# Sparse attention of a decoder step: index products of two heads at once on the two halves of the rows

## The chip, the cores and the metric

The kernel runs on one core of a Trainium2 chip. The metric is the device time of one execution in microseconds; three runs of the kernel before gave 6071.93, 6077.05 and 6092.36, median 6077.05.

## The reference

One layer of a hybrid decoder: an RMS norm, one input projection, three groups of attention heads (A: dilated windows, B: sparse, C: cross attention into 256 memory tokens), gates, an output projection, a residual and a final norm, for a prompt of 4096 tokens and for 8 x 8 sampled tokens. The change lies in group B of the prompt:

```python
dots = jnp.einsum('nthd,nsd->ntsh', qi, ki) * IDX_DIM ** -0.5          # 8 index heads of 64
score = jnp.einsum('ntsh,nth->nts', jax.nn.relu(dots), wi) * IDX_HEADS ** -0.5
score = jnp.where(admissible[None], score, -jnp.inf)
_, sel = lax.top_k(score, topk)                                        # 256 keys a query
...
s = jnp.einsum('ntkgd,ntjkd->ntkgj', qg, kg) * HEAD_DIM ** -0.5        # 6 heads of 64, 2 key heads
p = jax.nn.softmax(s, axis=-1)
return jnp.einsum('ntkgj,ntjkd->ntkgd', p, vg)
```

All is float32. The index score of a query and a key is a sum over eight heads of a weight times the rectified product of the head's query with the one index key.

## The kernel before

Five stages follow one another, each a block of its own for all engines: projection of the tokens, window and cross attention, sparse attention of the prompt (`attend_sparse`), attention of the sampled tokens, output projection.

In `attend_sparse` a tile is 128 queries; there are 32. Tile t sees 128(t + 1) keys, cut into chunks of 512, the last of them narrower. The order of all work is written out by hand: `slots` lists, for each tile, pairs (n, g) of a head n (six a tile, counted through) and a chunk g, and each engine runs over the same list `in_order`, in its own queue, tied to the others by semaphores alone. In the slot (n, g) of tile t:

- TensorE turns the exponentials of chunk g of head n - 2 (`turn`, L1103), computes the scores of chunk g of head n (`scores`, L1077), then its share of the index products of tile t + 2 (`index`, L1086), and multiplies the chunk turned one slot ago with the values (`values`, L1113). In the last slot of a tile it also sums over the rows whose search failed (`count_undone`, L1092).
- VectorE takes the reciprocal of a finished head's sum (`inverse`, L1257), adds the selection's bias to the scores while it copies them out of PSUM (`biased`, L1242), adds its share of the rectified index products to the tile's index score X (`add_index`, L1274 for the first head, L1277 for the others), and does its part of the search for the 256th largest index score of tile t + 1 (`parts_here`: `centre`, `begin`, `count`, `mask`, `eight`, `take`, `bias`).
- ScalarE evicts the turned chunk (`pT_out`, L1153), scales the finished head's output when there is one (`out`, L1197; it needs `inverse`), takes the exponentials of head n - 1 (`exps`, L1145), rectifies index products (`relus`, L1162) and does its statistics and counts of the search (L1171, L1175, L1180, L1187).
- SyncE loads queries and index queries ahead and stores finished tiles.

An index product is one head h (0 to 7) by one chunk c: `index_items(t)` lists them, two chunks of each head after one another, and a slot takes an equal share of the list. The index query of a head is 64 high; `iq` holds it twice, on rows 0 to 63 and again on rows 64 to 127, as `ikT` holds the key, so that a product runs over all 128 rows and comes out doubled. `relus` takes the 2 out (`scale=0.5`). The rectified halves of a head lie in one row of `relu`, a ring of three rows of 1024; `add_index` takes a row when its second half is there.

Every matrix product in float32 appears in the trace as two MATMULs with a weight load (PEld) each; a transpose as one.

Scores, index products and the failure count share four PSUM banks `SC` in the order in which TensorE issues them (`ring`, `ring_users`); `bank(r)` waits until the user four places before has been copied out: for a score that is `s_biased` of VectorE, for an index product `relu_done` of ScalarE. `TP` (turned) and `OP` (outputs) have two banks each.

Window attention (L662) issues its products of two heads on rows 0 to 63 and rows 64 to 127, one after the other, into different banks. The sampled stage mixes products over 128 rows (L1698) and over 64 rows (L1706).

## Time and profile before

| | |
|---|---|
| median of three runs | 6077.05 us |
| the profiled execution: its own time | 6080.38 us |
| its span | 6078.4 us |
| sparse stage in it, first score product to the start of the last tile | 2202 to 5075 us |
| granted TensorE clock, mean | 0.962 |
| TensorE (PE) busy | 5649.1 us, 93% |
| VectorE (DVE) busy | 3305.4 us, 54% |
| ScalarE (ACT) busy | 2938.6 us, 48% |
| `index` L1086, MATMULs | 2272, busy 1086.6 us |
| `scores` L1077, MATMULs | 1728, busy 848.8 us |

The profile lists one execution. A line such as L1086 is a line of the kernel. A group of instructions has its count (x), its busy time, the mean length of one and the idle time of the engine just before, with what ended it. MATMULs are pipelined: one is listed until its modelled end, while the next has begun, so starts tell their rate better than lengths. The chain of waits that ended last lies wholly in the output projection and does not reach the sparse stage; since the stages follow one another, what the sparse stage loses or gains moves the stages behind it.

### The profile page before, as it was taken

The page shows a single profiled execution, that of the slowest core. Times are in us where ns is not written, and L with a number is a line of the kernel's source. Part 1 is how long each engine was busy: PE and PEld are TensorE (multiplying, and loading weights), DVE is VectorE, ACT ScalarE, POOL GpSimd, SP SyncE. Part 2 cuts the span into 40 slices and gives each one's busy share as a digit, 9 for nine tenths or more (in the row PEclk, how much of TensorE's full clock was granted, in tenths as well). Part 3 has the DMA queues.
Part 4 walks back from the last instruction along what each step waited for, and adds up shares of the span by engine and source line. Part 5 has one row for each costly group of instructions (what it writes and reads, how often), then busy time and mean ns, then how long its engine had stood idle before and what let it go on. Part 6 is the DMA issues. An engine that isn't in the chain of part 4 may idle for free. (4 is left out here: it accounts for less than half of the span.)

```text
span 6078.4 us, 78080 instructions
## 1 busy us (share of the span) xinstructions
PE 5649.1 (93%) x25717; PEld 3527.0 (58%) x25717; DVE 3305.4 (54%) x9525; ACT 2938.6 (48%) x5968; POOL 109.9 (2%) x190
## 2 busy tenths in 40 slices
PE   9999999999999967899899999999999999896998
PEld 4555555554799944555556566556666667443443
DVE  2111111111676757887778787777777764353554
ACT  1222222222566734566666666767767775221332
POOL 0000000000101100000000000000000000000000
PEclk9999999999999978899999999999999999698999
DMA  4111111111511131111000000000000000314443
GB/s 144 48 59 48 57 48 48 59 48 60 145 53 44 38 102 32 41 33 30 11 13 7 13 7 7 13 7 7 7 7 7 4 5 3 106 57 147 149 149 123
DMA packets 221321, 301.83 MB, mean 50 GB/s; under 512 B 38178, under 2 KB 176994, under 8 KB 220834
## 3 DMA queue, kind: packets, MB, share of 16 engines
q1 hardware_dynamic: 208594, 256.79, 13.4%
q0 software_dynamic: 12368, 40.71, 1.8%
q8 instruction: 170, 2.79, 0.2%
q14 instruction: 189, 1.55, 0.1%
HBM read 189.92 MB, written 120.08 MB: 51 GB/s over the span
## 5 line engine op out<-in xcount | busy, mean ns | idle before, releaser
L429 PE MATMUL t_zp<-t_w,t_xT 128*128 128x456 f32 (+1 forms) x3696 | 1410.8, 541 | 6.8 <-DVE t_w L363 6.1
L1086 PE MATMUL p_SC<-p_ikT,p_iq 128*128 128x512 f32 (+3 forms) x2272 | 1086.6, 584 | 168.2 <-DVE p_mc L1242 166.7
L1113 PEld LDWEIGHTS p_OP<-p_bv,p_PT 128*128 128x128 f32 x6336 | 857.5, 196 | 395.2 <-issue 333.3
L429 PEld LDWEIGHTS t_zp<-t_w,t_xT 128*128 128x128 f32 x3696 | 695.5, 190 | 662.1 <-issue 654.2
L1077 PE MATMUL p_SC<-p_bkT,p_bq 128*128 128x512 f32 (+3 forms) x1728 | 848.8, 574 | 20.3 <-DVE p_mc L1242 20.3
L1113 PE MATMUL p_OP<-p_bv,p_PT 128*128 128x65 f32 x6336 | 825.2, 272 | 16.9 <-ACT p_PT L1153 16.5
L1086 PEld LDWEIGHTS p_SC<-p_ikT,p_iq 128*128 128x128 f32 x2272 | 426.2, 196 | 706.7 <-issue 378.5
L1277 DVE SCALAR_TENSOR_TENSOR p_X<-p_relu,p_iw,p_X 128x1024 f32<-128x1024 f32 (+7 forms) x546 | 608.7, 1115 | 299.6 <-ACT p_relu L1162 293.8
L1162 ACT ACTIVATE p_relu<-p_SC 128x512 f32<-128x512 f32 (+3 forms) x1136 | 622.3, 567 | 297.3 <-PE p_SC L1086 272.8
L231 ACT ACTIVATE t_z<-t_zp,t_rstd 128x456 f32<-128x456 f32 (+1 forms) x231 | 146.6, 635 | 1131.2 <-PE t_zp L429 1131.2
L1242 DVE CUSTOM_DVE_ANT_0 p_S<-p_SC,p_bias 128x512 f32<-128x512 f32 (+3 forms) x864 | 552.6, 642 | 248.4 <-PE p_SC L1077 198.9
L1153 ACT ACTIVATE p_PT<-p_TP 128x512 f32<-128x512 f32 (+3 forms) x864 | 485.9, 563 | 332.7 <-PE p_TP L1103 330.4
L1103 PE MATMUL p_TP<-p_ident,p_S 128*128 128x128 f32 x3168 | 504.6, 279 | 47.8 <-ACT p_S L1145 47.7
L1145 ACT ACTIVATE p_S<-p_S,p_negm 128x1024 f32<-128x1024 f32 (+7 forms) x480 | 478.6, 997 | 13.3 <-DVE p_mjunk L1248 12.9
L2194 PE MATMUL f_zp<-f_w,f_mixT 128*128 128x512 f32 x1056 | 469.8, 604 | 0.0
L771 ACT ACTIVATE w_S<-w_S,w_o 128x256 f32<-128x256 f32 (+1 forms) x704 | 336.3, 478 | 196.6 <-DVE w_o L732 196.4
L1313 DVE TENSOR_SCALAR_CACHE_REDUCE p_Y<-p_X,p_col 128x1024 bf16<-128x1024 f32 (+6 forms) x354 | 425.8, 1203 | 0.6
L1103 PEld LDWEIGHTS p_TP<-p_ident,p_S 128*128 128x128 f32 x3168 | 390.7, 159 | 58.2 <-ACT p_S L1145 50.9
L349 DVE COPY t_qT<-t_tp 128x512 f32<-128x512 f32 (+1 forms) x132 | 80.7, 653 | 488.2 <-PE t_tp L419 488.2
L2194 PEld LDWEIGHTS f_zp<-f_w,f_mixT 128*128 128x128 f32 x1056 | 203.0, 195 | 244.3 <-issue 244.3
L1077 PEld LDWEIGHTS p_SC<-p_bkT,p_bq 128*128 128x128 f32 x1728 | 269.2, 196 | 24.4 <-DVE p_mc L1242 22.8
L732 DVE CUSTOM_DVE_ANT_0 w_S<-w_SC,w_band 128x256 f32<-128x256 f32 (+1 forms) x576 | 196.3, 390 | 153.3 <-PE w_SC L662 143.8
(254 smaller groups left out, 5144.2 us busy)
## 6 DMA issues: line engine op xcount, KB each, us to landing
scr_qkT<-t_qT SPq DMA_DIRECT2D x33, 960.0 KB, 3.7
scr_part<-w_o POOLq DMA_DIRECT2D x96, 198.0 KB, 2.3
f_part<-scr_part SPq DMA_DIRECT2D x32, 594.0 KB, 4.8
t_x<-in_x_prompt SPq DMA_DIRECT2D x32, 512.0 KB, 3.7
f_gate<-scr_gate SPq DMA_DIRECT2D x32, 512.0 KB, 7.3
f_x<-in_x_prompt SPq DMA_DIRECT2D x32, 512.0 KB, 3.4
out_y_p<-f_y POOLq DMA_DIRECT2D x32, 512.0 KB, 6.6
p_iq<-scr_qkT SPq DMA_DIRECT2D x120, 128.0 KB, 2.9
```

The costliest lines, as they stand in the source:

```text
L429: mm = pe.matmul(bank(u, p, c)[:, 0:n], xT[:, p, k, :], w[:, k, a:a + n], start=(k == 0), stop=(k == KD - 1))
L1077: pe.matmul(bank(ring["B", n, g])[:, 0:w], bq[:, t % 2, n % HEADS, :], bkT[:, 512 * g:512 * g + w], start=True, stop=True).then_inc(s_read ...
L1086: pe.matmul(bank(ring["I", t, k])[:, 0:w], iq[:, t % 2, h, :], ikT[:, 512 * c:512 * c + w], start=True, stop=True).then_inc(s_ready, 1)
L1103: mm = pe.transpose(TP[m % 2][:, b, :], S[:, n % 3, c0:c0 + P], ident[:, :])
L1113: mm = pe.matmul(OP[n % 2][:, 0:HD + 1], PT[:, m % 2, b, :], bv[:, 4 * g + b, s * (HD + 1):(s + 1) * (HD + 1)], start=(g == 0 and b == 0), ...
L1145: act.activation(S[:, n % 3, a:b], S[:, n % 3, a:b], ACT.Exp, scale=-1.0, bias=negm[:, p:p + 1])\
L1153: act.activation(PT[:, m % 2, 0:nb, :], TP[m % 2][:, 0:nb, :], ACT.Copy).then_inc(pT_ready, 1)
L1162: act.activation(relu[:, j % 3, 512 * (c % 2):512 * (c % 2) + w], SC[r % 4][:, 0:w], ACT.Relu, scale=0.5)\
L1242: dve.tensor_tensor_reduce(S[:, n % 3, cols], SC[r % 4][:, 0:w], bias[:, cols], -SCALE, -FAR, ALU.add, ALU.min, mc[:, p, g:g + 1]).then_in ...
L1277: dve.scalar_tensor_tensor(x, r, w, x, ALU.mult, ALU.add).then_inc(idx_added, 1)
L1313: passed_ = dve.tensor_scalar(G[:, a:a + w], X[:, t % 2, a:a + w], c(W + 1), None, ALU.is_gt, ALU.add, accum_out=c(CN + i) if n > 1 else c ...
L2194: mm = pe.matmul(zp[2 * p + i][:, :], mixT[:, p, k * P:(k + 1) * P], w[:, k, i * 512:(i + 1) * 512], start=(k == 0), stop=(k == KD - 1))
```

## The change

The index queries are laid out once: heads 2i on rows 0 to 63 and 2i + 1 on rows 64 to 127 of `iq[:, p, i, :]`, in one DMA. An item of the index list is now a pair of heads by a chunk: two products, each over its half of the rows, into a bank of its own (`IX[0]`, `IX[1]`). Each waits for the rectification of the pair before in the same bank. The scores (and the failure count) keep two of the four banks, in a ring of their own. ScalarE rectifies the two products without the scale; `relu` has four rows; `add_index` adds both heads of a pair when the second chunk is there. On ScalarE the scaling of a finished head's output moves from behind the eviction to the end of the slot.

```diff
     def index_items(t):
-        return [(h, big, c) for big in range((n_chunks(t) + 1) // 2) for h in range(8)
+        return [(i, big, c) for big in range((n_chunks(t) + 1) // 2) for i in range(4)
                 for c in range(2 * big, min(2 * big + 2, n_chunks(t)))]
...
-        iq, iw = sb("iq", [P, 2, 8, P]), sb("iw", [P, 2, 8])
+        iq, iw = sb("iq", [P, 2, 4, P]), sb("iw", [P, 2, 8])
...
-        relu = sb("relu", [P, 3, 1024])
+        relu = sb("relu", [P, 4, 1024])
...
-        SC = [ctx.enter_context(nc.psum_tensor(f"p_SC{i}", [P, 512], F32)) for i in range(4)]
+        SC = [ctx.enter_context(nc.psum_tensor(f"p_SC{i}", [P, 512], F32)) for i in range(2)]
+        IX = [ctx.enter_context(nc.psum_tensor(f"p_IX{i}", [P, 512], F32)) for i in range(2)]
...
             def index_queries(t):
                 p = t % 2
-                for a in range(2):
-                    for s in range(2):
-                        sp.dma_start(iq[a * HD:(a + 1) * HD, p, s:8:2, :],
-                                     qkT[t * P + s * HD:t * P + (s + 1) * HD, T_IQ * P:T_AQ * P]
-                                     .rearrange("p (s c) -> p s c", c=P)).then_inc(iq_in[p], 16)
+                sp.dma_start(iq[:, p, :, :], qkT[t * P:(t + 1) * P, T_IQ * P:T_AQ * P]
+                             .rearrange("p (s c) -> p s c", c=P)).then_inc(iq_in[p], 16)
...
-                    sp.wait_ge(s_ready, ring["I", t + 2, 8 * n_chunks(t + 2) - 1] + 1)
+                    sp.wait_ge(i_ready, first_item[t + 3])
                     sp.wait_ge(idx_added, first_sum[t + 3])
                     index_queries(t + 4)
...
             def bank(r):
-                if r >= 4:
-                    kind, count = ring_users[r - 4]
-                    pe.wait_ge({"B": s_biased, "I": relu_done, "U": told}[kind], count)
-                return SC[r % 4]
+                if r >= 2:
+                    kind, count = score_users[r - 2]
+                    pe.wait_ge({"B": s_biased, "U": told}[kind], count)
+                return SC[r % 2]
...
             def index(t, k):
-                h, big, c = index_items(t)[k]
+                i, big, c = index_items(t)[k]
...
-                pe.matmul(bank(ring["I", t, k])[:, 0:w], iq[:, t % 2, h, :], ikT[:, 512 * c:512 * c + w],
-                          start=True, stop=True).then_inc(s_ready, 1)
+                for s in range(2):
+                    if first_item[t] + 2 * k:
+                        pe.wait_ge(relu_done, first_item[t] + 2 * k + s - 1)
+                    half = slice(s * HD, (s + 1) * HD)
+                    pe.matmul(IX[s][:, 0:w], iq[half, t % 2, i, :], ikT[half, 512 * c:512 * c + w],
+                              start=True, stop=True).then_inc(i_ready, 1)
...
             def relus(t, k):
-                h, big, c = index_items(t)[k]
-                w, r = width(t, c), ring["I", t, k]
-                j = first_sum[t] + 8 * big + h
-                if j >= 3:
-                    act.wait_ge(idx_added, j - 2)
-                act.wait_ge(s_ready, r + 1)
-                act.activation(relu[:, j % 3, 512 * (c % 2):512 * (c % 2) + w], SC[r % 4][:, 0:w], ACT.Relu, scale=0.5)\
-                    .then_inc(relu_done, 1)
+                i, big, c = index_items(t)[k]
+                w = width(t, c)
+                for s in range(2):
+                    j = first_sum[t] + 8 * big + 2 * i + s
+                    if j >= 4:
+                        act.wait_ge(idx_added, j - 3)
+                    act.wait_ge(i_ready, first_item[t] + 2 * k + s + 1)
+                    act.activation(relu[:, j % 4, 512 * (c % 2):512 * (c % 2) + w], IX[s][:, 0:w], ACT.Relu)\
+                        .then_inc(relu_done, 1)
...
                 if turned_at(s):
                     pT_out(*turned_at(s))
-                out_if_last(turned_at(s - 2))
                 if 1 <= n <= NH and g % 2 == 0 and g < n_chunks(tile_of(n - 1)):
                     exps(n - 1, g // 2)
...
                         count(t, part[1], len(pieces(t)) - lent(t) + part[2])
+                out_if_last(turned_at(s - 2))
...
             def add_index(t, k):
-                h, big, cc = index_items(t)[k]
+                i, big, cc = index_items(t)[k]
                 if cc != min(2 * big + 1, n_chunks(t) - 1):
                     return
                 a, b = 1024 * big, min(1024 * (big + 1), P * (t + 1))
...
-                dve.wait_ge(relu_done, first_item[t] + k + 1)
...
+                x = X[:, t % 2, a:b]
+                dve.wait_ge(iq_in[t % 2], 32 * (t // 2))
+                for h in (2 * i, 2 * i + 1):
+                    j = first_sum[t] + 8 * big + h
+                    r, w = relu[:, j % 4, 0:b - a], iw[:, t % 2, h:h + 1]
+                    dve.wait_ge(relu_done, first_item[t] + 2 * k + h % 2 + 1)
+                    if h == 0:
+                        dve.scalar_tensor_tensor(x, r, w, ties[:, a:b], ALU.mult, ALU.add).then_inc(idx_added, 1)
+                    else:
+                        dve.wait_ge(idx_added, j)
+                        dve.scalar_tensor_tensor(x, r, w, x, ALU.mult, ALU.add).then_inc(idx_added, 1)
```

The rest of the diff gives the scores' uses of `ring` their new name `score_ring`, adds the semaphore `i_ready`, and adapts the counts that are waited for.

## Rows read from the trace of the kernel before

**Rows 1.** The page, part 1: busy time, share of the span and instructions of each engine.

```profile
PE 5649.1 (93%) x25717; PEld 3527.0 (58%) x25717; DVE 3305.4 (54%) x9525; ACT 2938.6 (48%) x5968; POOL 109.9 (2%) x190
```

**Rows 2.** Stretches: length; busy us (count) of PE, PEld, DVE, ACT, POOL; granted clock; DMA.

```profile
2245.00:2535.00 290.00, 217.77 (x912) 136.58 (x911) 228.06 (x795) 137.73 (x303) 0.00 (x0) 0.88 0.12 34
2535.00:2803.00 268.00, 240.14 (x1108) 154.76 (x1107) 216.55 (x676) 172.22 (x333) 0.00 (x0) 0.93 0.13 34
2803.00:3148.00 345.00, 312.69 (x1514) 200.99 (x1513) 267.86 (x758) 225.27 (x390) 0.00 (x0) 0.98 0.06 15
3148.00:3567.00 419.00, 391.07 (x1909) 250.97 (x1908) 332.26 (x869) 272.33 (x469) 0.00 (x0) 0.98 0.03 10
3567.00:4064.00 497.00, 470.61 (x2310) 304.02 (x2310) 376.81 (x937) 336.70 (x539) 0.00 (x0) 0.98 0.03 8
4064.00:4644.00 580.00, 547.91 (x2707) 354.01 (x2706) 420.10 (x1012) 403.74 (x653) 0.00 (x0) 0.99 0.03 7
4644.00:4962.00 318.00, 305.15 (x1510) 198.66 (x1509) 225.66 (x531) 223.78 (x346) 0.00 (x0) 0.98 0.02 6
```

**Rows 3.** Timeline of PE in tile 26: start us, us, group, count.

```profile
4485.64 1.02 PE L1077 MATMUL p_SC<-p_bkT,p_bq 128*128 128x512 f32 x2
4486.50 1.24 PE L1086 MATMUL p_SC<-p_ikT,p_iq 128*128 128x512 f32 x4
4487.58 0.67 PE L1113 MATMUL p_OP<-p_bv,p_PT 128*128 128x65 f32 x5
```

**Rows 4.** Timeline of PE, window stage: windows 1802.20 to 1802.30 and 1800 to 1806.

```profile
1802.26 0.61 PE L662 MATMUL w_SC<-w_keys,w_aq 64*128 64x256 f32 x2
...
1802.26 1.78 PE L662 MATMUL w_SC<-w_keys,w_aq 64*128 64x256 f32 x12
```

**Rows 5.** Timeline of PE in the sampled stage.

```profile
5328.82 1.05 PE L1706 MATMUL d_SC<-d_window,d_sel 64*48 64x512 f32 x2
5329.81 1.06 PE L1698 MATMUL d_SC<-d_kT,d_qa 128*48 128x512 f32 x2
5330.80 0.63 PE L1706 MATMUL d_SC<-d_window,d_sel 64*48 64x512 f32 x1
```

**Rows 6.** Groups by line and shape, PE, sparse stage: count, busy us, mean ns, idle before.

```profile
L1086 PE MATMUL p_SC<-p_ikT,p_iq 128*128 128x512 f32 x1920 | 994.0, 619 | 164.7 <-DVE p_mc L1242 163.2 <-ACT p_relu L1162 0.7
L1086 PE MATMUL p_SC<-p_ikT,p_iq 128*128 128x384 f32 x128 | 51.7, 496 | 3.5 <-DVE p_mc L1242 3.5
L1086 PE MATMUL p_SC<-p_ikT,p_iq 128*128 128x256 f32 x112 | 32.4, 386 | 0.0
L1086 PE MATMUL p_SC<-p_ikT,p_iq 128*128 128x128 f32 x112 | 20.8, 283 | 0.0
```

**Rows 7.** Waits, 2200 to 5000 us: who waited for whom, us, times, longest us.

```profile
ACT p_relu L1162 <- PE p_SC L1086: 272.8, 397, 35.9
PE p_SC L1086 <- DVE p_mc L1242: 166.7, 114, 5.5
PE p_TP L1103 <- ACT p_S L1145: 47.7, 16, 6.7
PEld p_OP L1113 <- ACT p_PT L1153: 42.2, 63, 4.8
PE p_SC L1077 <- DVE p_mc L1242: 20.3, 10, 3.6
```

**Rows 8.** Groups of instructions by line, whole span: columns as in rows 6.

```profile
L1162 ACT ACTIVATE p_relu<-p_SC 128x512 f32<-128x512 f32 (+3 forms) x1136 | 622.3, 567 | 297.3 <-PE p_SC L1086 272.8 <-DVE p_X L1277 9.5 <-DVE p_X L1274 1.8
L1277 DVE SCALAR_TENSOR_TENSOR p_X<-p_relu,p_iw,p_X 128x1024 f32<-128x1024 f32 (+7 forms) x546 | 608.7, 1115 | 299.6 <-ACT p_relu L1162 293.8 <-issue 1.0
L1242 DVE CUSTOM_DVE_ANT_0 p_S<-p_SC,p_bias 128x512 f32<-128x512 f32 (+3 forms) x864 | 552.6, 642 | 248.4 <-PE p_SC L1077 198.9 <-DVEq L1445 27.7 <-PE p_TP L1103 6.5
L1197 ACT ACTIVATE p_o<-p_OP,p_linv 128x64 f32<-128x64 f32 x192 | 60.1, 313 | 347.1 <-DVE p_linv L1257 346.3
```

**Rows 9.** The page, part 6: DMA issues, KB each, us to landing.

```profile
p_iq<-scr_qkT SPq DMA_DIRECT2D x120, 128.0 KB, 2.9
```

More of the change, by code:

```diff
@@ L913, in attend_sparse @@
                           + n + 1 + whole + 5 + SLOW_STEPS)
-    ring, ring_users = {}, []
+    score_ring, score_users = {}, []
     for n in range(NH + LOOK):
@@ L918, in attend_sparse @@
             if n < NH and g < n_chunks(tile_of(n)):
-                ring["B", n, g] = len(ring_users)
-                ring_users.append(("B", first_chunk[n] + g + 1))
-            for t, k in index_share(n, g):
-                ring["I", t, k] = len(ring_users)
-                ring_users.append(("I", first_item[t] + k + 1))
+                score_ring["B", n, g] = len(score_users)
+                score_users.append(("B", first_chunk[n] + g + 1))
             if asks_here(n, g):
                 t = n // HEADS + 1
-                ring["U", t] = len(ring_users)
-                ring_users.append(("U", t - 1))
+                score_ring["U", t] = len(score_users)
+                score_users.append(("U", t - 1))
     with ExitStack() as ctx:
@@ L971, in attend_sparse @@
         stored = [sem(f"stored{p}") for p in range(2)]
+        i_ready = sem("i_ready")
         s_ready, relu_done, idx_added, s_biased, max_ready = (
@@ L1048, in _ @@
                 if t + 2 < NT:
-                    sp.wait_ge(s_ready, ring["B", HEADS * t + 5, n_chunks(t) - 1] + 1)
+                    sp.wait_ge(s_ready, score_ring["B", HEADS * t + 5, n_chunks(t) - 1] + 1)
                     queries(t + 2)
@@ L1076, in scores @@
                 w = width(t, g)
-                pe.matmul(bank(ring["B", n, g])[:, 0:w], bq[:, t % 2, n % HEADS, :], bkT[:, 512 * g:512 * g + w],
+                pe.matmul(bank(score_ring["B", n, g])[:, 0:w], bq[:, t % 2, n % HEADS, :], bkT[:, 512 * g:512 * g + w],
                           start=True, stop=True).then_inc(s_ready, 1)
             def index(t, k):
-                h, big, c = index_items(t)[k]
+                i, big, c = index_items(t)[k]
                 if k == 0:
-                    pe.wait_ge(iq_in[t % 2], 80 * (t // 2))
+                    pe.wait_ge(iq_in[t % 2], 32 * (t // 2))
                     pe.wait_ge(keys_in[t // 8], KEYS_IN[t // 8])
                 w = width(t, c)
-                pe.matmul(bank(ring["I", t, k])[:, 0:w], iq[:, t % 2, h, :], ikT[:, 512 * c:512 * c + w],
-                          start=True, stop=True).then_inc(s_ready, 1)
+                for s in range(2):
[4 more added lines that the diff above has]
+                              start=True, stop=True).then_inc(i_ready, 1)
             def count_undone(t):
-                to = bank(ring["U", t])
+                to = bank(score_ring["U", t])
                 pe.wait_ge(asked, t - 1)
@@ L1236, in biased @@
                 t, p = tile_of(n), n % 2
-                w, r = width(t, g), ring["B", n, g]
+                w, r = width(t, g), score_ring["B", n, g]
                 if g == 0 and n >= 3:
@@ L1267, in add_index @@
                 a, b = 1024 * big, min(1024 * (big + 1), P * (t + 1))
-                j = first_sum[t] + 8 * big + h
-                x, r, w = X[:, t % 2, a:b], relu[:, j % 3, 0:b - a], iw[:, t % 2, h:h + 1]
-                if k == 0:
-                    dve.wait_ge(iq_in[t % 2], 80 * (t // 2))
-                dve.wait_ge(relu_done, first_item[t] + k + 1)
-                if h == 0:
-                    dve.scalar_tensor_tensor(x, r, w, ties[:, a:b], ALU.mult, ALU.add).then_inc(idx_added, 1)
-                else:
-                    dve.wait_ge(idx_added, j)
-                    dve.scalar_tensor_tensor(x, r, w, x, ALU.mult, ALU.add).then_inc(idx_added, 1)
+                x = X[:, t % 2, a:b]
[9 more added lines that the diff above has]
+                        dve.scalar_tensor_tensor(x, r, w, x, ALU.mult, ALU.add).then_inc(idx_added, 1)
             def centre(t):
@@ L1432, in finish @@
             def finish(t):
-                dve.wait_ge(s_ready, ring["U", t] + 1)
+                dve.wait_ge(s_ready, score_ring["U", t] + 1)
                 dve.sem_inc(passed, 1)
-                link(dve.tensor_copy(undone[:, :], SC[ring["U", t] % 4][0:1, 0:1]))
+                link(dve.tensor_copy(undone[:, :], SC[score_ring["U", t] % 2][0:1, 0:1]))
                 dve.sem_inc(told, 1)
```

2 lines of the change are left out of this document (1 added, 1 removed).

## The prediction

> **What bounds the kernel now.** The page's line of busy time comes first: PE is busy for 93% of the span, DVE for 54%, ACT for 48% [rows 1]. That is a mean over five stages that follow one another, so the second view is the table of stretches, cut where the sparse stage starts its query tiles 2, 8, 12, 16, 20, 24 and 28 [rows 2]. From tile 12 on (2803 to 4962 us) PE is busy for 2027 of 2159 us, DVE for 1623, ACT for 1462. Before 2535 us no engine is: PE 75%, DVE 79% of the stretch. So the late tiles hang on TensorE and the early ones on waits between engines. Third, the table of waits: what PE waits for is mostly the bank, that is the DVE's biasing of an earlier product (166.7 us at L1086), then the exponentials (47.7 us); ACT in turn waits 272.8 us for index products [rows 7], and the DVE 293.8 us for rectified rows [rows 8]. Reducing TensorE's work in the index products is therefore worth something in the late tiles, as long as the DVE does not take over.
>
> **The index products on TensorE.** A product of 512 columns is two MATMULs. In an undisturbed stretch the two of L1077 take 4486.50 - 4485.64 = 0.86 us, 0.43 each, and the four of L1086 behind them (two of 512, two of 128) 1.08 us, so 0.11 for one of 128 [rows 3]. Two heads now cost 4 x 0.43 = 1.72 us a 512-chunk, 4 x 0.32 = 1.29 a 384-chunk, 0.86 a 256-chunk and 0.44 a 128-chunk.
>
> After the change the two heads lie on rows 0 to 63 and 64 to 127. Half-row products run in the window stage: a window that ends at 1802.30 already has two of L662, so the second starts within 0.04 us of the first, and both are over after 0.61. Twelve of them are over after 1.78 us: five further steps of two in 1.17 us, 0.234 a step of 256 columns [rows 4], where the columns alone would take 0.215. I take a step of two as the larger of 0.234 us and 0.43 us per 512 columns.
>
> Going over to half rows and back is new in this stage. The sampled stage alternates two half-row MATMULs of 512 columns with two full ones: 5328.82, 5329.81, 5330.80, that is 0.99 us for two where the stream takes 0.86 [rows 5]. Each change of rows so costs 0.13 us, 0.26 a pair, since biased scores and values on either side use all rows. The Trainium skill ("TensorEngine Tiling (Array Packing)", Tiling Modes) speaks against the change here: switching the tiling mode drains TensorE. It gives no price; the trace agrees, with the 0.13 us. Without a drain the sum below would be 568 x 0.26 = 148 us better.
>
> A pair then costs 2 steps and 0.26: 1.12 us at 512, 0.90 at 384, 0.73 at 256 and at 128. The by-shape rows give the counts, four MATMULs to a pair: 480 pairs of 512, 32 of 384, 28 of 256, 28 of 128 [rows 6]. The gain is 480 x 0.60 + 32 x 0.39 + 28 x 0.13 - 28 x 0.29 = 288 + 12.5 + 3.6 - 8.1 = 296 us of TensorE's time. By the stretches of rows 2 (a tile carries the index of the tile two ahead) this is about 20, 27, 37, 47, 56, 66 and 38 us; 6 more lie before 2245.
>
> **What of it reaches the end.** PE would be busy for 198, 213, 276, 345, 415, 482 and 268 us; DVE's work stays. The share DVE/PE, now 1.05, 0.90, 0.86, 0.85, 0.80, 0.77, 0.74, becomes 1.15, 1.02, 0.97, 0.96, 0.91, 0.87, 0.84. How far a stretch exceeds PE's work follows that share in rows 2: 1.33, 1.12, 1.10, 1.07, 1.06, 1.06, 1.04. I read the new stretches off this list. At 0.97 and 0.96 I choose 1.14, just above the 1.12 at 0.90 and well under the line to 1.33, as the first stretch's tiles are short and full of small dependent steps: 314 and 393 us for 345 and 419. At 0.91, 0.87 and 0.84 I take 1.12, 1.105 and 1.07: 464, 533 and 287 us for 497, 580 and 318. For tiles 8 to 11 DVE leads: 217 x 1.19 = 258 for 268. Tiles below 8 gain nothing. What the clock loses in waits is in these ratios (granted 0.88 and 0.93 in the first two stretches, 0.98 or 0.99 after). Sum: 31 + 26 + 33 + 47 + 31 + 10 = 178 us, six tenths of TensorE's gain.
>
> **The rings.** Scores now take turns on two banks of their own, so a score waits for the biasing two slots back, where with four shared banks a product often waited for that of the slot before. That can give back at most the 187 us that PE waits for it (166.7 and 20.3) [rows 7]. The index banks have no spare: the next pair waits until ACT has rectified the last. ACT needs 2 x 0.57 us for the two [rows 8]. Between two pairs PE has the values, the transposes and the scores of a slot: 8 x 0.11 + 4 x 0.11 + 0.86 = 2.2 us, taking 0.11 for each short MATMUL as above. This hides the 1.14 us, provided that ACT is there; if that cover is gone, 1.14 us a pair (568 x 1.14 = 648 us) is the upper end, 0 the lower. I take 0 net for the two rings, as the 397 waits of ACT for index products show ACT ahead of PE.
>
> **Scaling at the slot's end.** ACT stands 347.1 us before the 192 scalings, waiting for the DVE's reciprocal [rows 8]; behind it in its queue were the slot's exponentials, rectifications and counts, which PE's transposes and index products and DVE's sums wait for. Now only the next slot's eviction of transposes stands behind it. At best this ends PE's 47.7 us for the exponentials, at worst it adds as much again to the 42.2 us (weight loads) that PE waits for evictions [rows 7]. I take a quarter of 47.7: 12 us of gain.
>
> **DVE.** The same 624 sums of 1.1 us, but two in one slot and none in others; a slot with two holds 2.2 us plus 0.64 of biasing [rows 8]. Queued behind them is the next slot's biasing, which PE's second next score waits for; rival 3 is the price of that. The added wait on the queries' load before each pair is not shown; the nearest DVE row, 0.64 us [rows 8], x 312 = 200 us would be the upper end, on an engine with 536 us idle in the late tiles, nothing the lower; I take nothing, since the load landed two tiles before. The four relu rows cover two pairs, as three covered three heads; ACT waits 11.3 us for them now (9.5 + 1.8 [rows 8]), no cost taken. Query loads become one DMA in place of four (120 now, 2.9 us to landing) [rows 9]; SP issues them at the same point, two tiles ahead, so nothing; uncovered, 30 x 2.9 = 87 us. Dropping the scale of 0.5 changes no instruction count.
>
> **Sum.** The profiled execution took 6080.4 us (span 6078.4), 3.3 above the median of 6077.05. 6080 - 178 - 12 = 5890, by the median's scale 5887.
>
> **Rivals.**
> 1. TensorE remains the bound everywhere from tile 12 on and the bank waits go with the ring: (2027 - 243) x 1.045 = 1864 for 2159, and 0 to 15 early: about 5775. For it: DVE would still idle; against: DVE/PE near 1 never went with under 1.1.
> 2. The halves don't fully overlap. The kernel issues both MATMULs of one head before those of the other; if TensorE started them strictly so, only the second of one head and the first of the other would run side by side. That is three steps in place of two: 3 x 0.43 + 0.26 = 1.55 us at 512, a gain of 0.17 x 480 + 0.06 x 32 - 0.10 x 28 - 0.52 x 28 = 66 us of TensorE's time, of which six tenths, 40, arrive: 6037. The Trainium skill ("TensorE: Matmul & The Clock Gate", Part 3) has MATMULs strictly in order, by which it would be so; the trace of the window stage disagrees, with two started at once and six steps for twelve [rows 4]. For it: in the window stage no wait stands between the two, here one does.
> 3. The DVE becomes the bound with its idle time unchanged: its sums in twos make it late for the biasing, and a score waits two slots. The late stretches keep their 2159 us: 6060 to 6077. For: 293.8 us of its waits are for rectified rows that come no earlier; against: 21 to 29% of idle time there [rows 2].
> 4. Slower: the single pair of index banks. Place: the index product of slot s + 1, held until ACT has rectified slot s, while ACT sits in a statistic, a count or the wait for the reciprocal. It decides from 296 / 568 = 0.52 us a pair on; at 0.75 us it costs 426 - 296 = 130 us: 6207. For: no slack in the ring, and 347.1 us of reciprocal waits that only move; against: ACT ahead in 397 of 1136 rectifications.
>
> **Chances.** Forecast 0.62 (own range 5800 to 5985), rival 1 0.08, rival 2 0.06, rival 3 0.11, rival 4 0.13. 0.3%, 18 us, is about what can be told from no change. Rival 3 splits 4 to 7 over that line: faster 0.62 + 0.08 + 0.06 + 0.04 = 0.80, same 0.07, slower 0.13. The range leaves rival 4 out above and most of rival 1 below: 5785 to 6065.
>
> **What would show it.** Index MATMULs 64 rows high, starting in twos 0.43 us apart at 512 columns, 0.13 us lost on each side; PE's busy time down by some 300 us, idle time up by 100 to 150; PE waiting for ACT at the index line under 0.2 us a pair, for the DVE at the scores less than now; DVE at 83 to 87% of the late stretches. PE waits for rectifications over 300 us in all, or starts of single half-row MATMULs, prove it wrong.

## The result, and the profile after

The changed kernel takes 5998.33 us (median of four runs, 5994.40 to 6005.83) where the kernel before, beside it, takes 6079.19. The ratio is 0.9868 [95% interval 0.9856 to 0.9881]: 81 us faster, where 190 were forecast. The sign and the wide range (5785 to 6065) held; the size and the forecast's own range (5800 to 5985) did not, and no rival's number fits either.

All of it lies in the sparse stage. It is measured here from its first MATMUL's start to its last one's end, which are the two ends of a stretch. (The sampled stage behind it lasts 234 to 240 us in the profiled executions of e1, e4, e5, e7, e9, e11 and e15 and 271 to 274 us in all others, so the experiments are compared by the length of the sparse stage and not by their whole times.) Each such length comes from one execution. Executions of one kernel differ by some 20 us (the kernel before mostly took 6069 to 6092), so no difference under 20 us is taken as shown here. Columns as in [rows 2]; the kernel before, then the changed one:

```profile
2189.20:5198.00 3008.80, 2754.82 (x13588) 1802.98 (x13588) 2213.38 (x6073) 1938.86 (x3295) 0.00 (x0) 0.96 0.06 16
```

```profile
2186.70:5111.10 2924.40, 2651.25 (x13588) 1602.48 (x13588) 2215.96 (x6073) 1901.88 (x3295) 0.00 (x0) 0.93 0.05 14
```

The stage is 84 us shorter, PE is busy for 104 us less in place of some 300, its idle time grows by 19 us in place of 100 to 150, and the granted clock is lower. The stretches that answer to [rows 2], cut where the changed kernel starts the same tiles:

```profile
2238.00:2518.00 280.00, 221.02 (x912) 124.15 (x912) 228.28 (x790) 139.28 (x303) 0.00 (x0) 0.79 0.11 29
2518.00:2779.00 261.00, 234.47 (x1110) 138.11 (x1110) 216.56 (x679) 168.62 (x333) 0.00 (x0) 0.90 0.12 31
2779.00:3120.00 341.00, 304.28 (x1510) 177.15 (x1509) 268.70 (x758) 221.33 (x391) 0.00 (x0) 0.93 0.04 13
3120.00:3531.00 411.00, 375.22 (x1909) 221.54 (x1908) 331.32 (x867) 266.51 (x469) 0.00 (x0) 0.94 0.03 7
3531.00:3999.00 468.00, 440.01 (x2310) 260.09 (x2309) 377.66 (x938) 326.18 (x538) 0.00 (x0) 0.97 0.02 7
3999.00:4560.00 561.00, 518.52 (x2710) 306.36 (x2709) 420.08 (x1012) 393.72 (x653) 0.00 (x0) 0.96 0.02 6
4560.00:4869.00 309.00, 289.63 (x1511) 174.72 (x1510) 225.73 (x531) 219.41 (x346) 0.00 (x0) 0.95 0.02 5
```

They gain 10, 7, 4, 8, 29, 19 and 9 us, where 0, 10, 31, 26, 33, 47 and 31 were forecast: most is missing in tiles 12 to 19 and 24 to 29. The clock fell in every stretch, from 0.88 to 0.79 in the first and from 0.98 to 0.95 in the last. VectorE is busy for 78% of the late stretches, where 83 to 87% were forecast.

What one pair costs shows in single MATMULs of tile 26, two pairs six microseconds apart (timeline of PE in the changed kernel, narrow windows; start us, us, group, count, idle time before):

```profile
4269.12 0.59 PE L1073 MATMUL p_SC<-p_bkT,p_bq 128*128 128x512 f32 x1
4269.64 0.70 PE L1087 MATMUL p_IX<-p_ikT,p_iq 64*128 64x512 f32 x2
4270.18 0.59 PE L1087 MATMUL p_IX<-p_ikT,p_iq 64*128 64x512 f32 x2
4270.70 0.32 PE L1114 MATMUL p_OP<-p_bv,p_PT 128*128 128x65 f32 x1
...
4274.29 0.69 PE L1087 MATMUL p_IX<-p_ikT,p_iq 64*128 64x512 f32 x1 [1.18 <-ACT p_relu L1164]
4274.78 1.12 PE L1087 MATMUL p_IX<-p_ikT,p_iq 64*128 64x512 f32 x3
4275.31 0.59 PE L1087 MATMUL p_IX<-p_ikT,p_iq 64*128 64x512 f32 x1
4275.83 0.32 PE L1114 MATMUL p_OP<-p_bv,p_PT 128*128 128x65 f32 x1
```

The first pair found its banks free: its MATMULs start in twos, 0.53 us apart in place of the 0.43 taken, and the last two lead the values by 0.52. With 0.09 us lost on entry (0.52 from the last score MATMUL, whose 512 columns stream in 0.43) and 0.05 behind the first value (the second starts 0.16 later, not 0.11), it costs 1.20 us, not 1.12. The second pair waited for ScalarE (its x3 are the MATMULs after the first; the row below is the last of them). The banks are rectified one after the other, so the halves ran 0.49 us apart, and the pair took 1.54 us from its first start to the values in place of 1.06. Of the 476 pairs of 512 columns that stand alone in a slot, 99 ran apart like this. That is one of the prediction's signs of being wrong: starts of single half-row MATMULs.

Waits from 2200 to 5000 us in the changed kernel, against [rows 7] (us, times, longest):

```profile
ACT p_relu L1164 <- PE p_IX L1087: 258.6, 297, 2.4
PEld p_IX L1087 <- ACT p_relu L1164: 202.4, 223, 5.6
ACT p_o L1199 <- DVE p_linv L1259: 189.2, 74, 6.8
PE p_SC L1073 <- DVE p_mc L1244: 92.7, 55, 4.6
PE p_IX L1087 <- ACT p_relu L1164: 73.4, 77, 4.8
PE p_OP L1114 <- ACT p_o L1199: 31.2, 10, 6.8
PE p_TP L1104 <- ACT p_S L1146: 24.1, 15, 3.5
PE p_SC L1073 <- DVEq L1440: 23.5, 20, 2.8
```

The 166.7 us that PE waited at the index products for the biasing are gone. In their place it waits at the scores (92.7 against 20.3), for rectifications (73.4; its weight loads 202.4), for the late scalings (31.2 against 0.5) and for VectorE's copy of the failure count (23.5), which now holds one of only two score banks. The last two stand in none of the prediction's steps.

Where rectifications come late, ScalarE's own queue tells why (timeline of ACT, the same tile):

```profile
4273.65 1.07 ACT L1164 ACTIVATE p_relu<-p_IX 128x512 f32<-128x512 f32 x2
4274.61 3.29 ACT L1177 ACTIVATE p_Y<-p_X,p_col 128x3584 bf16<-128x3584 f32 x1
...
4279.59 1.10 ACT L1164 ACTIVATE p_relu<-p_IX 128x512 f32<-128x512 f32 x2
```

And PE beside it:

```profile
4277.22 1.02 PE L1073 MATMUL p_SC<-p_bkT,p_bq 128*128 128x512 f32 x2
4280.26 1.18 PE L1087 MATMUL p_IX<-p_ikT,p_iq 64*128 64x512 f32 x3 [2.02 <-ACT p_relu L1164]
```

A statistic over a whole row of X takes 3.29 us. Behind it ScalarE still has a scaling, the eviction of the turned chunk and exponentials. The next pair's two rectifications run only at 4279.59, and TensorE, done with the scores by 4278.2, starts its next pair at 4280.26.

### The profile page after: what moved, and what is told of

The parts are those of the page before. It is cut to its first block and busy times, and to the rows that moved or that the text cites. A ratio compares the mean times of both kernels' runs of the same rounds, so it can differ in the third digit from the quotient of the medians.

```text
span 5992.8 us, 78065 instructions
## 1 busy us (share of the span) xinstructions
PE 5545.8 (93%) x25717; PEld 3325.7 (55%) x25717; DVE 3308.4 (55%) x9525; ACT 2902.1 (48%) x5968; POOL 110.3 (2%) x190
## 5 line engine op out<-in xcount | busy, mean ns | idle before, releaser
L1114 PEld LDWEIGHTS p_OP<-p_bv,p_PT 128*128 128x128 f32 x6336 | 837.7, 200 | 607.5 <-issue 476.1
L1073 PE MATMUL p_SC<-p_bkT,p_bq 128*128 128x512 f32 (+3 forms) x1728 | 898.2, 603 | 117.0 <-DVE p_mc L1244 92.7
L1114 PE MATMUL p_OP<-p_bv,p_PT 128*128 128x65 f32 x6336 | 902.9, 286 | 56.1 <-ACT p_o L1199 31.2
L1087 PE MATMUL p_IX<-p_ikT,p_iq 64*128 64x512 f32 (+3 forms) x2272 | 701.2, 650 | 74.0 <-ACT p_relu L1164 73.4
L1164 ACT ACTIVATE p_relu<-p_IX 128x512 f32<-128x512 f32 (+3 forms) x1136 | 581.5, 566 | 269.8 <-PE p_IX L1087 258.6
L1104 PE MATMUL p_TP<-p_ident,p_S 128*128 128x128 f32 x3168 | 520.8, 285 | 24.7 <-ACT p_S L1146 24.1
L1087 PEld LDWEIGHTS p_IX<-p_ikT,p_iq 64*128 64x128 f32 x2272 | 217.6, 197 | 512.2 <-issue 305.7
```

Source lines behind the costliest of these rows:

```text
L1073: pe.matmul(bank(score_ring["B", n, g])[:, 0:w], bq[:, t % 2, n % HEADS, :], bkT[:, 512 * g:512 * g + w], start=True, stop=True).then_inc( ...
L1087: pe.matmul(IX[s][:, 0:w], iq[half, t % 2, i, :], ikT[half, 512 * c:512 * c + w], start=True, stop=True).then_inc(i_ready, 1)
L1104: mm = pe.transpose(TP[m % 2][:, b, :], S[:, n % 3, c0:c0 + P], ident[:, :])
L1114: mm = pe.matmul(OP[n % 2][:, 0:HD + 1], PT[:, m % 2, b, :], bv[:, 4 * g + b, s * (HD + 1):(s + 1) * (HD + 1)], start=(g == 0 and b == 0), ...
L1164: act.activation(relu[:, j % 4, 512 * (c % 2):512 * (c % 2) + w], IX[s][:, 0:w], ACT.Relu)\
```

## The experiments

Lengths are those of the sparse stage, from the row shown with each run (columns as in [rows 2]). Behind the row stand the run's median time and its ratio to the kernel before, with the 95% interval. Cuts in the code are marked with three dots.

### Which edit brings what

**e3**: the kernel before with the move of the scaling alone.

```diff
                 if turned_at(s):
                     pT_out(*turned_at(s))
-                out_if_last(turned_at(s - 2))
...
                         count(t, part[1], len(pieces(t)) - lent(t) + part[2])
+                out_if_last(turned_at(s - 2))
```

> The kernel before with nothing but the scaling moved to the end of the slot. Theory A: TensorE waited 48 us for exponentials, of which a part goes, and values wait for the scaling in the first tiles: minus 0 to 30 us, 6050 to 6080. Theory C: 5990 to 6030.

```profile
2188.10:5145.80 2957.70, 2732.62 (x13588) 1790.81 (x13588) 2207.14 (x6073) 1952.24 (x3295) 0.00 (x0) 0.97 0.06 16
```

```profile
PE p_TP L1103 <- ACT p_S L1145: 5.3, 4, 2.4
```

6027.22 us, 0.9922 [0.9895, 0.9948], in theory C's range. The move alone brings 51 us of the stage; 12 were taken. The second row is a wait of e3 from 2200 to 5000 us: of the 47.7 us that TensorE waited for exponentials [rows 7], 42 are gone.

**e2**: the changed kernel with the same edit reversed.

> The changed kernel with the scaling of a finished head back behind the eviction. Theory A: rectifications wait behind the reciprocal again and the index banks have no spare, so TensorE's wait for them grows: plus 30 to 80 us, 6030 to 6080. Theory C: it loses most of the gain, 6060 or more. Rival (the late scaling is worth nothing, values wait for it as much as the others did): within 15 us of 5998.

```profile
2189.10:5216.20 3027.10, 2698.25 (x13588) 1642.66 (x13588) 2220.38 (x6073) 1901.31 (x3295) 0.00 (x0) 0.91 0.05 13
```

```profile
ACT p_o L1199 <- DVE p_linv L1259: 405.6, 137, 9.8
PE p_IX L1087 <- ACT p_relu L1164: 164.0, 105, 8.4
```

6066.59 us, 0.9995 [0.9973, 1.0018]: without the late scaling the change gains nothing (its stage is 18 us longer than before, no more than two executions differ by). The second view (waits of e2, 2200 to 5000 us) says where it goes: ScalarE stands 405.6 us before scalings with the rectifications behind it, and TensorE's waits for these rise from 73.4 to 164.0 us. Within the change the move is worth 103 us.

**e1**: the changed kernel, each product over all rows again.

```diff
...
-                    half = slice(s * HD, (s + 1) * HD)
-                    pe.matmul(IX[s][:, 0:w], iq[half, t % 2, i, :], ikT[half, 512 * c:512 * c + w],
+                    pe.matmul(IX[s][:, 0:w], iq[:, t % 2, 2 * i + s, :], ikT[:, 512 * c:512 * c + w],
...
```

The queries are then held twice and loaded in four DMAs, and the scale of 0.5 returns. e1, and e8, e12 and e14 below, also keep X in two tensors and do without the scratch tensor `mjunk`; no run tries that alone.

> The changed kernel with its banks, pairs, relu rows and late scaling, but each index product over all 128 rows again (queries and keys held twice, factor 0.5 in the rectification). Theory A (the halves gain 274 us of TensorE's time, counted from the starts of MATMULs; waits for the other engines and the slower clock behind them take 190 back): TensorE has 274 us more to do, waits and low clock shrink by part of it, 6070 to 6160 us. Theory B (half-row MATMULs are themselves what keeps the clock low): the time at 1.2 GHz in the sparse stage falls from 410 us to the 208 us of before, and the time lies at 6050 to 6090. Theory C (the gain is that of the banks and of the late scaling, the halves give nothing): 5990 to 6020.

```profile
2189.00:5164.00 2975.00, 2744.51 (x13588) 1798.77 (x13588) 2217.50 (x6073) 1936.70 (x3295) 0.00 (x0) 0.97 0.06 16
```

6047.83 us, 0.9956 [0.9929, 0.9983], just under theory B's range and in neither of the others. The time at 1.2 GHz (a granted clock of 0.5), worked out from the granted clock of the two stages, falls from 412 to 173 us, as B has it; that does not part the halves' own effect from that of waits. So 51 (scaling) - 17 (rings, pairs, sums in twos: 2975.0 against e3's 2957.7) + 51 (halves: 2924.4) make the 84; the 17 alone would not be told from nothing. The halves bring 51 of some 260 us that they take off TensorE.

### VectorE's sums

**e5**: the changed kernel, both sums of a pair one slot later, still together; **e4**: only the second head's.

First e5's edit, then e4's:

```diff
+                for t, k in index_share(*in_order[s - 1]) if place[n, g][0] else []:
+                    add_index(t, k)
                 for t, k in index_share(n, g):
-                    add_index(t, k)
+                    if place[n, g][0] == place[n, g][1] - 1:
+                        add_index(t, k)
```

```diff
-            def add_index(t, k):
+            def add_index(t, k, which):
...
-                for h in (2 * i, 2 * i + 1):
+                for h in (2 * i + which,):
...
+                for t, k in index_share(*in_order[s - 1]) if place[n, g][0] else []:
+                    add_index(t, k, 1)
                 for t, k in index_share(n, g):
-                    add_index(t, k)
+                    add_index(t, k, 0)
+                    if place[n, g][0] == place[n, g][1] - 1:
+                        add_index(t, k, 1)
```

(The last lines of either add in a tile's last slot what would be left over.)

> The changed kernel with both sums of a pair put off to the next slot of the tile, still two in one slot. The sparse stage, from its first to its last MATMUL, lasts 3009 us before, 2924 in the changed kernel, 2860 with the sums in two slots. Theory A (two sums in one slot make VectorE late for the next biasing): as in the changed kernel, 2900 to 2940 us. Rival D (the gain was that VectorE no longer stands before the rectification of its own slot): 2850 to 2880.

> The changed kernel with the sum of a pair's second head put off to the next slot of the tile, so that VectorE has at most one sum of this kind and its biasing in a slot where it had two. Theory A with the lump as the cause of TensorE's 146 us before score products: this wait falls to 70 to 110 us, the low clock with it, 5935 to 5975 us. Rival (two banks for scores are the cause, the lump is not): wait and time as in the changed kernel, 5985 to 6010.

```profile
2189.20:5059.40 2870.20, 2616.80 (x13588) 1583.08 (x13588) 2206.55 (x6073) 1900.88 (x3295) 0.00 (x0) 0.94 0.05 14
```

```profile
2188.50:5048.30 2859.80, 2618.22 (x13588) 1587.91 (x13588) 2196.67 (x6073) 1902.42 (x3295) 0.00 (x0) 0.94 0.05 14
```

Waits of TensorE at the scores, e5 and e4, 2200 to 5000 us:

```profile
PE p_SC L1073 <- DVE p_mc L1244: 53.2, 45, 3.0
PE p_SC L1073 <- DVE p_mc L1244: 53.1, 40, 3.2
```

Waits of VectorE before sums in the same time, the changed kernel and e4 ("issue" means that the profile names no releaser):

```profile
DVE p_X L1280 <- issue: 110.2, 111, 4.5
DVE p_X L1280 <- issue: 87.5, 90, 4.0
```

5908.49 us, 0.9723 [0.9706, 0.9739], and 5891.57 us, 0.972 [0.9669, 0.9771]: 54 and 65 us off the stage, which tells neither from the other. TensorE's waits at the scores for the biasing fall from 92.7 to some 53 us in both. e5 keeps the two sums together, so their lump does not cost that much by itself. It takes away the time that VectorE stood before sums in the pair's own slot until ScalarE had rectified, with the next biasing behind it. Together with the sums at L1277, before which the profile names ScalarE, this idle time is 150 us in the changed kernel and 7 in e5. But e4 keeps 124 of the 150 us, splits the lump, and gains as much. Either edit lets VectorE reach the next biasing sooner; how the cost splits between the wait and the lump is not shown. e4's stage is 149 us shorter than that of the kernel before.

**e12**: the kernel before with late scaling, four rows and a head's sum one slot later.

> The kernel before with the scaling at the slot's end (alone: sparse stage 2957.7 us), four rows in the ring of rectified heads, and a head's sum one slot later; the index products over all rows in the four shared banks as before. Theory A (VectorE that waits in its slot for rectified rows, with the next biasing behind, holds up the kernel before too): 25 to 70 us, a stage of 2885 to 2935. Theory B (with four shared banks and one sum at a time that wait was off the path; only the pair's two sums and the two score banks put it there): within 15 us, a stage of 2943 to 2973.

```profile
2189.40:5102.80 2913.40, 2720.54 (x13588) 1787.15 (x13588) 2192.70 (x6073) 1948.29 (x3295) 0.00 (x0) 0.97 0.06 16
```

5987.07 us, 0.9827 [0.9788, 0.9865]: 44 us under e3, in theory A's range. The wait before the sums held up the kernel before as well (the fourth row, which came with it, was not tried alone). Without any halves its stage comes out as short as the change's.

**e8**: e4 with products over all rows.

> The changed kernel with the second head's sum one slot later (as in the run where only the second sum was deferred, sparse stage 2859.8 us), but each index product runs over all 128 rows again (queries held twice, scale 0.5). It leaves TensorE some 260 us more to do. Theory A (TensorE is the bound once VectorE no longer stands in its own slot): the halves are worth more here than the 51 us they are worth with both sums at once (2975.0 against 2924.4): 90 to 160 us, so a sparse stage of 2950 to 3020. Theory B (what the halves free is lost in the index banks of single depth whatever the sums do): again 40 to 60, a stage of 2900 to 2920.

```profile
2188.30:5130.30 2942.00, 2736.95 (x13588) 1795.29 (x13588) 2200.09 (x6073) 1939.92 (x3295) 0.00 (x0) 0.97 0.06 16
```

6014.18 us, 0.9877 [0.9842, 0.9912]. With the sums deferred the halves are worth 82 us, just under theory A's 90 to 160 and well over B's 40 to 60. e8 is 29 us longer than e12. The two differ in the banks, in the pairs, and in that e8 still adds a pair's first head in its own slot, so what the banks cost over all rows is not shown.

### The banks

**e9**: e4 with four banks shared in the order of issue, a pair taking two of them. **e10**: the changed kernel with the failure count in the second index bank. **e11**: e4, the count there, and the scaling early in tiles 0 to 3.

> The kernel with the two sums in two slots (2860 us in the sparse stage), and the four banks shared again by scores and index products in the order of issue, a pair taking two. Theory A (130 us of waits at the index products come from a pair of banks without a spare): these fall to 40 to 80, waits for the biasing rise by up to 40; stage 2800 to 2850, time 20 to 60 us less. Rival (the ring of four ties TensorE to the slot before as it did, and costs as much): 2850 to 2900.

> The changed kernel with the failure count in the second index bank in place of one of the two score banks; nothing else. Theory A (the count holds one of only two score banks at a tile's end, and the scores behind it wait for VectorE's copy): TensorE's waits of the scores for that copy, 23.5 us in the changed kernel with 29.2 us of weight loads, go, and the sparse stage shortens by 15 to 45 us, from 2924 to 2880 to 2910. Theory B (VectorE reaches the next biasing no earlier, so the wait only moves to the next score's bank): less than 10 us, a stage of 2915 to 2930.

> The changed kernel with three edits together: the second head's sum one slot later, the failure count in the second index bank, and the scaling of a finished head right behind the eviction in tiles 0 to 3 and at the slot's end from tile 4 on (in the first tiles TensorE's values wait for the late scaling, 31 us). If the three add up: 65 for the sum, 15 to 30 for the count, 10 to 25 for the first tiles, a sparse stage of 2800 to 2840. If the count's wait only moves, 2835 to 2860, the stage of the deferred sum alone less the first tiles. Above 2865 one of the edits costs what another gives.

```profile
2190.20:5123.40 2933.20, 2617.86 (x13588) 1582.77 (x13588) 2200.51 (x6073) 1907.71 (x3295) 0.00 (x0) 0.92 0.05 14
```

```profile
PE p_SC L1092 <- DVE p_mc L1249: 212.7, 133, 7.6
```

5971.19 us, 0.9823 [0.9807, 0.984]. In a shared ring (first e9's stage, then the largest of PE's waits) the halves wait 212.7 us for the biasing, and the stage is 73 us longer than e4's, above both ranges: for a pair of halves the banks of their own are worth that much.

```profile
2189.70:5120.80 2931.10, 2666.09 (x13588) 1617.03 (x13588) 2215.49 (x6073) 1902.20 (x3295) 0.00 (x0) 0.92 0.05 14
```

```profile
PE p_IX L1091 <- ACT p_relu L1162: 23.0, 28, 1.2
```

e10: 5996.57 us, 0.9861 [0.9833, 0.9888], no gain. The scores' wait for the copy is gone, but the count itself now waits 23.0 us for the rectification of its bank: the wait moved, as theory B had it, to a place that it did not name.

```profile
2187.10:5057.50 2870.40, 2623.41 (x13588) 1588.42 (x13588) 2196.50 (x6073) 1900.54 (x3295) 0.00 (x0) 0.93 0.05 14
```

e11: 5940.93 us, 0.977 [0.9747, 0.9793], a stage of 11 us more than e4's, so nothing adds up. It missed every gain expected: the values' 31 us for the scalings go (against the changed kernel), but from 2190 to 2520 us TensorE's waits for exponentials rise from 0.7 to 28.7 us.

### The load of the other engines

**e6** and **e7**: the kernel before and the changed one with most of the search left out on both engines. **e13** and **e14**: e4 and e8 so lightened. **e15** and **e16**: the changed kernel, lightened on ScalarE or on VectorE alone. For example (e15):

```diff
...
-                    act.activation(G[:, 0:L], X[:, t % 2, 0:L], ACT.Copy, accum_out=col[:, SUM:SUM + 1])\
+                    act.activation(G[:, 0:32], X[:, t % 2, 0:32], ACT.Copy, accum_out=col[:, SUM:SUM + 1])\
...
```

> The kernel before with the search's counts, statistics, mask and maximum over 32 columns a piece (the selection is then another one, and the fallback never runs), so that VectorE and ScalarE are far from full. Theory A (TensorE streams for 2637 us in this stage and loses the rest by waits): the stage falls from 3009 to 2680 to 2780 us, low clock under 100 us.

> The changed kernel with the same lightening. Theory A (the halves save 274 us of TensorE's time net of the changes of rows; the slow clock follows waits): the stage is 220 to 290 us shorter than in the lightened kernel before, and the time at low clock falls from 410 us to under 200. Theory B (half-row MATMULs themselves keep the clock low): low clock stays above 300 us and the stage is less than 200 us shorter.

```profile
2188.90:4935.50 2746.60, 2664.32 (x13588) 1775.52 (x13588) 1753.07 (x6073) 1656.30 (x3295) 0.00 (x0) 0.99 0.06 17
```

```profile
2188.20:4792.20 2604.00, 2490.53 (x13588) 1521.22 (x13588) 1748.21 (x6073) 1597.71 (x3295) 0.00 (x0) 0.97 0.06 15
```

e6 takes 5814.63 us, 0.9569 [0.955, 0.9588], e7 5655.81, 0.9308 [0.928, 0.9335]. The change as a whole is then worth 143 us of the stage, in place of 84. That is less than theory A's 220 to 290, as theory B had it; but the time at 1.2 GHz, some 159 us by e7's granted clock, is under 200, as theory A had it.

> The changed kernel with the second head's sum one slot later and with most of the search's work left out on both engines: its statistics and counts and VectorE's counts, mask and maxima run over 32 columns in place of up to 1024 (or a whole row), so the selection is another one. To be compared with the next run, the same over all 128 rows. Theory A (VectorE's and ScalarE's work beside TensorE is what keeps the freed time from the end): the halves are worth 180 to 250 us here, near TensorE's own saving of 257; a sparse stage of 2540 to 2590. Theory B (the two index banks without a spare, filled again only once ScalarE has rectified, hold it whatever the other engines' load): 80 to 140, a stage of 2590 to 2630.

> The run before with each index product over all 128 rows again (queries held twice, scale 0.5); the same work of the search left out. Both theories: TensorE is the bound, sparse stage 2720 to 2800, as the kernel before with the same work left out took 2746.6. Theory A: 180 to 250 us more than the run before; theory B: 80 to 140 more.

```profile
2189.30:4731.20 2541.90, 2454.62 (x13588) 1503.35 (x13588) 1735.62 (x6073) 1601.89 (x3295) 0.00 (x0) 0.98 0.06 16
```

```profile
2188.00:4904.80 2716.80, 2655.59 (x13588) 1774.88 (x13588) 1741.54 (x6073) 1659.65 (x3295) 0.00 (x0) 0.99 0.07 18
```

5613.85 us, 0.9249 [0.9208, 0.9289], and 5782.54 us, 0.9514 [0.9458, 0.957]. The halves are worth 175 us here against 82 under the full load: between the two theories' ranges, next to A's, and e13's stage lies in A's. Of the some 257 us that the halves take off TensorE, 175 were missing in e4 (257 - 82); the work beside TensorE so accounts for 93 of them (175 - 82).

> The changed kernel with the search's statistics and counts on ScalarE alone cut to 32 columns (the selection is another one; some 380 us of ScalarE's work gone, VectorE's untouched). With both engines cut the sparse stage was 2604.0 in place of 2924.4, 320 us less. If ScalarE's queue is what TensorE's index products, transposes and values wait for: 150 to 250 of the 320, a stage of 2675 to 2775, and TensorE's waits for rectifications under 100 us. If VectorE is what stands in the way: 30 to 110, a stage of 2815 to 2895.

> The changed kernel with the search's counts, mask and maxima on VectorE alone cut to 32 columns (the selection is another one; some 500 us of VectorE's work gone, ScalarE's untouched). If VectorE is what stands in the way: 180 to 280 of the 320 us that both cuts gave, a stage of 2645 to 2745, and TensorE's waits for the biasing under 50 us. If ScalarE's queue is: 40 to 130, a stage of 2795 to 2885.

```profile
2189.30:4957.30 2768.00, 2569.20 (x13588) 1557.29 (x13588) 2211.20 (x6073) 1595.90 (x3295) 0.00 (x0) 0.95 0.05 14
```

```profile
2189.40:4966.50 2777.10, 2587.25 (x13588) 1574.14 (x13588) 1750.69 (x6073) 1902.63 (x3295) 0.00 (x0) 0.94 0.05 14
```

5806.3 us, 0.9568 [0.9526, 0.961], and 5847.01 us, 0.9617 [0.9556, 0.9677]. e15 lies in the range for ScalarE's queue, e16 between its two ranges. Neither engine is "the" one: 306 us less of ScalarE's work shorten the stage by 156, 465 less of VectorE's by 147, and together they give 320 (e7). By the microsecond ScalarE's work weighs more, 0.51 against 0.32, though it is the least busy of the three.

## Why the forecast of 5887 failed

The table is an estimate of TensorE's time in the stage, worked out from the starts of its MATMULs from the first score product on (24 MATMULs before it are left out, and each column so adds up to 14 to 18 us less than the stage): columns at the full rate (0.43 us per 512 columns, 0.11 for a short MATMUL, two halves that start together counted once), 0.13 for each change of rows, what runs slower at the lower clock, and the rest, which is waits and the pair's own extra.

| | before | after | e8 | e4 | e14 | e13 |
|---|---|---|---|---|---|---|
| columns | 2637 | 2258 | 2637 | 2247 | 2637 | 2212 |
| changes of rows | 0 | 105 | 0 | 104 | 0 | 101 |
| slow clock | 85 | 164 | 67 | 144 | 17 | 33 |
| waits and the rest | 269 | 383 | 222 | 351 | 49 | 181 |

**The index products on TensorE: right in kind, too large.** The halves run abreast. But a pair costs 1.20 us, not 1.12: 0.34 us over its columns where the two changes of rows were taken at 0.26. That is 480 x 0.08 = 38 us, so some 257 in place of 296. And 99 pairs run apart, 0.48 us each: 48 more. The overlap that rival 2 doubted is so lost in part for a fifth of the pairs, not through TensorE's order: the second bank is rectified later.

**What of it reaches the end: this step failed.** It took all 296 us off PE's busy time, read each stretch's length off a list of length against DVE/PE, and gave 178 us; 51 arrived in the change (e1 against it), 82 with the sums deferred. The list itself held. With the busy times measured in the seven stretches and straight lines between its points it gives 2655 us, and they took 2631. What failed is the busy time that was put into it: it falls by 93 us between e1 and the change (2744.5 to 2651.3), and of these 51 arrive, not far from the six tenths taken. Of the 203 us between 296 and 93, the pair's 38 and the 48 of pairs apart are above, and the clock makes 94: the prediction took it as given, but the loss at the lower clock (1.2 GHz) rises from 70 to 164 us between e1 and the change, in the table's terms. The rest, some 23 us, stays open.

Pairs apart and a lower clock come with waits, and shares of work do not tell these. They leave out the order within an engine: VectorE's sums in the pair's own slot cost 54 to 65 us (e5, e4) at an unchanged share. And they left out ScalarE, whose statistics stand before the rectifications that the single pair of banks needs. e15 shows it to weigh as much as VectorE, and there TensorE's waits for rectifications fall from 73.4 to 29.6 us.

**The rings: 0 taken.** Both mechanisms are there, of opposite sign. The bank waits went (166.7 us); waits for rectifications, the count and late scalings came. With the halves, banks of their own are worth 73 us (e9); over all rows their worth is not shown. Rival 4's place and cause are right (TensorE held while ScalarE sits in a statistic), its price is not: 73.4 us of PE's waits, and the change stayed faster. With ScalarE back in its wait for the reciprocal (e2), these are 164.0 us, and the gain is gone.

**Scaling at the slot's end: 12 taken, 51 measured alone and 103 in the change.** The place was right, the size was not: a quarter of the 47.7 us was taken, and 42 of them went (e3). ScalarE had stood 347 us before the scalings [rows 8], with exponentials and rectifications behind these in its queue. In the change the rectifications weigh as well: TensorE's waits for them are 91 us longer without the move (e2).

**DVE: no cost taken, 54 to 65 measured.** Rival 3 named the place (the next biasing behind the sums) but blamed the two sums in a lump. e5 keeps the lump and gains 54 us by ending the wait before it; e4 splits it and gains 65 with most of the wait left.

The two errors have opposite signs, and that the sign of the forecast came true is luck in part. Without the late scaling, priced too low, the change gains nothing (e2).

What stays open: of the 257 us, e13 still lacks 82 with both engines lightened, and a part of this is the pairs that run apart; 24 pairs do so there. How much is due to the banks without a spare was not tried. Nor is it settled whether half-row products lower the clock by themselves. At like busy shares of PE (e8 2737 of 2942, 93.0%, and e16 2587 of 2777, 93.2%) the granted clock is 0.97 with full rows and 0.94 with halves; on the other side e13, with halves, has 0.98, and loses 33 us to the clock against 17 in e14.

## What to carry to other kernels

Work taken off the busiest engine arrives only as far as the order within the other engines' queues lets it; look for an instruction that waits for this slot's result with the next slot's work behind it, and put it off by one slot: here 54 to 65 us, about what the halves brought. Where a queue stands long before a small instruction (347 us before 192 scalings of 0.31 us), try that instruction at the slot's end: here 51 us, four times what TensorE's own waits were taken to say. When two results leave through two banks without a spare, put the work of the engine that empties them beside the other engine's in the estimate. In the changed kernel ScalarE's load counted as much as VectorE's (e15, e16). That the banks are the reason is argued from the waits; the kernel before was not lightened on one engine alone.

## What the runs showed of the hardware

- Half-row MATMULs of 512 columns start in twos 7 ns apart (4269.643 and 4269.650 us), and the next two 0.53 us later, where full-row ones follow at 0.43. The Trainium skill ("TensorE: Matmul & The Clock Gate", Part 3) has MATMULs start strictly in program order. The trace differs: the kernel calls for one head's product, two MATMULs of which the second signals its end, before the other's; in both pairs shown the two that don't signal start first, so the other head's first MATMUL goes ahead of the first head's second. In the pair at 4274.29 both weight loads of the first head come before those of the second (4274.290, 4274.398, 4274.778 and 4274.886 us), while the second head's first MATMUL (4274.779) starts before the first head's second (4274.825).
- A pair of two heads by 512 columns costs 1.20 us, 0.34 more than its columns at the full-row rate: 0.09 before its first start, 0.10 in each of its two steps, 0.05 behind the first value. How much of this is the change of rows and how much the pace of half rows is not shown. "TensorEngine Tiling (Array Packing)" of the Trainium skill, Tiling Modes, has a drain at a change of mode, without a price; the trace agrees in that time is lost there.
- With the same half-row MATMULs the granted clock of the stage mostly goes with TensorE's idle time: 0.91 with 329 us idle (e2), 0.93 with 273 (the change), 0.94 with 242 (e4), 0.98 with 87 (e13); e10, with 0.92 at 265, does not fit. With full rows it is 0.97 with 231 us idle (e1).
